# A hybrid decoder layer: weights of the merge stage cast in DRAM during the loop, memory tokens normed in the loop

**Profiler page.** The page is one execution under the profiler, slowest core; times in us unless marked ns, Lnnn a source line. Parts: engine busy times, 40 slices in busy tenths (PEclk is TensorE's granted clock), DMA queues, the critical chain, the costliest instruction groups (busy, mean ns, idle before and its releaser), DMA issues.

```text
span 1906.2 us, 40880 instructions; the slowest of 8 cores (1888.7 to 1906.2 us)
## 1 busy us (share of the span) xinstructions
PE 1495.0 (78%) x14686; PEld 1071.6 (56%) x14791; DVE 835.9 (44%) x1682; ACT 849.1 (45%) x1933; POOL 447.7 (23%) x583
## 2 busy tenths in 40 slices
PE   2777777777777773157999889984859999999997
PEld 2667666677667652135777677771324444444443
DVE  2566666666666653013444344431534444442111
ACT  1566666666666662134554445543841111112111
POOL 3222222222223213003443132232420000020222
PEclk9899999989999986577999899997979999999999
DMA  9500100000100008992443333305642221254332
GB/s 172 87 24 24 43 25 24 24 27 24 37 30 18 13 10 14 194 195 69 112 112 90 67 69 69 54 13 139 205 143 34 45 34 34 45 86 103 111 111 77
DMA packets 84965, 133.70 MB, mean 70 GB/s; under 512 B 11520, under 2 KB 54528, under 8 KB 84768
## 3 DMA queue, kind: packets, MB, share of 16 engines
q0 software_dynamic: 29232, 48.93, 16.7%
q1 hardware_dynamic: 55536, 82.15, 16.2%
HBM read 143.89 MB, written 36.10 MB: 94 GB/s over the span
## 4 chain that ended last, share of the span: by engine, by line
PE 60%; ACT 11%; DVE 9%; issue 7%; DMA 6%; SPq 5%; POOL 1%; DVEq 0%; ACTq 0%; POOLq 0%; another core or an unknown queue 0%
PE psb L2441 8%; PE psb L2427 8%; PE psb L2422 8%; PE psb L1693 8%; PE psb L1157 6%; PE psb L1707 3%; PE psb L713 2%; PE psb L658 2%; DMA wgd<-w_in 2%; PE psb L699 2%; SPq L1644 2%; PE psb L2284 2%; SPq L1632 1%; PE psb L1785 1%; ACT L848 1%
## 5 line engine op out<-in xcount | busy, mean ns | idle before, releaser
L1693 PE MATMUL psb<-sxn,wgate 128*128 128x256 bf16 x1536 | 211.0, 283 | 4.4 <-ACT mgth L1727 4.2
L2422 PE MATMUL psb<-hnT,wfi 128*128 128x512 bf16 (+1 forms) x847 | 173.0, 342 | 13.3 <-DMA wfi<-w_ffn_in 11.6
L2427 PE MATMUL psb<-hnT,wfi 128*128 128x512 bf16 (+1 forms) x880 | 175.9, 343 | 0.0
L1765 POOL TENSOR_TENSOR mgacc<-mgacc,mgterm 128x256 f32<-128x256 f32 (+1 forms) x144 | 98.0, 680 | 325.5 <-DVE mgterm L1751 316.4
L2453 ACT ACTIVATE fth<-psb 128x512 f32<-128x512 f32 (+1 forms) x110 | 57.5, 522 | 254.7 <-PE psb L2422 253.0
L1693 PEld LDWEIGHTS psb<-sxn,wgate 128*128 128x128 bf16 x1536 | 149.6, 101 | 30.7 <-issue 7.0
L2441 PE MATMUL psb<-wfo,actT 128*128 128x512 bf16 (+1 forms) x733 | 160.8, 379 | 0.8
L1727 ACT ACTIVATE mgth<-psb 128x256 f32<-128x256 f32 (+1 forms) x216 | 78.7, 365 | 154.6 <-PE psb L1693 147.5
L2478 DVE SCALAR_TENSOR_TENSOR fs<-fth,psb 128x512 f32<-128x512 f32 (+1 forms) x110 | 65.4, 594 | 169.1 <-ACT fth L2453 166.7
L1751 DVE SCALAR_TENSOR_TENSOR mgterm<-mgth,psb 128x256 f32<-128x256 f32 (+1 forms) x144 | 57.2, 397 | 185.6 <-ACT mgth L1727 140.6
L2422 PEld LDWEIGHTS psb<-hnT,wfi 128*128 128x128 bf16 x880 | 75.8, 98 | 95.4 <-issue 13.0
(11 more groups left out here) (365 smaller groups left out, 3017.6 us busy)
## 6 DMA issues: line engine op xcount, KB each, us to landing
wfi<-w_ffn_in POOLq DMA_DIRECT2D x22, 512.0 KB, 5.1
xt<-x_prompt SPq DMA_DIRECT2D x16, 512.0 KB, 4.8
oxt<-x_prompt SPq DMA_DIRECT2D x16, 512.0 KB, 4.3
h_spill<-hall SPq DMA_DIRECT2D x16, 512.0 KB, 5.2
fhx<-h_spill SPq DMA_DIRECT2D x16, 512.0 KB, 5.2
y_prompt<-fyt SPq DMA_DIRECT2D x16, 512.0 KB, 3.7
wgate<-w_gate POOLq DMA_DIRECT2D x8, 768.0 KB, 69.3
wfo<-w_ffn_out POOLq DMA_DIRECT2D x22, 256.0 KB, 20.2
```

The lines of the kernel that those rows point to most:

```text
L1693: ins = h.matmul(PS[par][:, 0:W], lhsT=wg[fc][:, k, b, :], rhs=xn_of(g, k), start=(k == 0), stop=(k == 7))
L1765: h.tensor_tensor(out=acc[i % 2][:, 0:W], in0=acc[i % 2][:, 0:W], in1=term[t % 2][:, 0:W], op=ALU.add).then_inc(e.up("g_ad"), 1)
L2422: ins = h.matmul(PS[2 * par][:, 0:W], lhsT=wb[:, k, 0, :], rhs=hnT[:, k, s0:s0 + W], start=(k == 0), stop=(k == 7))
L2427: ins = h.matmul(PS[2 * par + 1][:, 0:W], lhsT=wb[:, k, 1, :], rhs=hnT[:, k, s0:s0 + W], start=(k == 0), stop=(k == 7))
```

**Timings so far.**

- time, median of 3: 1910.12 us
- profiled execution, its own time: 1907.76 us
- its span, slowest core (core 2): 1906.2 us
- spans of the 8 cores: 1888.7 to 1906.2 us
- TensorE busy with matmuls: 1495.0 us, 78%
- ScalarE, VectorE, GpSimd busy: 849.1, 835.9, 447.7 us
- DMA, mean of the span: 70 GB/s
- granted clock, core 2: 0.912

**Computes.**

```python
xn = rmsnorm(x, g_pre_mix)
(hg_q, hg_f, hg_i, hg_gate, gdn_qkv, gdn_z, gdn_a, gdn_b,
 mem_q, gates) = _split_in(xn @ w_in)
...   # o_hg: gated linear recurrence; o_gdn: causal conv, gated delta rule
k, v = jnp.split(rmsnorm(mem, g_mem) @ w_mem_kv, 2, axis=-1)
s = jnp.einsum('bthd,bmhd->bhtm', mq, mem_k) * (MEM_HD ** -0.5)
o_mem = jnp.einsum('bhtm,bmhd->bthd', softmax(s), mem_v)
g_hg, g_gdn, g_mem = jnp.split(jax.nn.sigmoid(gates), N_BRANCH, axis=-1)
merged = g_hg * (o_hg @ w_br_hg) + g_gdn * (o_gdn @ w_br_gdn) + g_mem * (o_mem @ w_br_mem)
h = x + rmsnorm(merged @ w_out, g_post_mix)
gate, up = jnp.split(rmsnorm(h, g_pre_ffn) @ w_ffn_in, 2, axis=-1)
y = h + rmsnorm((jax.nn.silu(gate) * up) @ w_ffn_out, g_post_ffn)
```

**Change tried.** Four weight sets of the merge stage are cast from float32 to bf16 by DMAs from DRAM to DRAM, one in each of iterations 2 to 14 of the loop, and the merge stage loads the bf16 copies. The two tiles of memory tokens run through the loop's normalisation as tiles 17 and 18. SBUF places of the weights and of the buffer for keys and values change, and so do the waits in front of the loads. The stores of the convolution rows move up into iteration 15, and the samples' convolution rows are computed later in their tile. The loads of the first spilled tokens no longer wait for all stores of the loop.

```diff
+    wkv_c = nc.dram_tensor("wkv_cast", [128, 8, 1024], BF16).ap()
+    wq_c = nc.dram_tensor("wq_cast", [128, 8, 512], BF16).ap()
+    wbr_c = nc.dram_tensor("wbr_cast", [3, 128, 4, 1024], BF16).ap()
+    wg_c = nc.dram_tensor("wg_cast", [8, 128, 8, 3, 128], BF16).ap()
...
     def x_rows(n):
+        if n >= 17:
+            return mem_prompt[128 * n - 128 * 17:128 * n - 128 * 16, :], 128
...
     def a_pool(e, n):
-        if n < 16:
-            x_xs_pool(e, n + 1)
+        x_xs_pool(e, n + 1)
+        cast_pool(e, n)
...
+    def cast_pool(e, n):
+        if n == 2:
+            e.h.dma_start(out=wkv_c, in_=w_mem_kv.rearrange("(k p) c -> p k c", p=128)).then_inc(S["st_wkvc"], 16)
+        if n == 3:
+            e.h.dma_start(out=wq_c, in_=w_in_v[:, :, 4104:4616]).then_inc(S["st_wqc"], 16)
+        if 4 <= n < 7:
+            e.h.dma_start(out=wbr_c[n - 4],
+                          in_=(w_br_hg, w_br_gdn, w_br_mem)[n - 4].rearrange("(k p) c -> p k c", p=128)).then_inc(S["st_wbrc"], 16)
+        if 7 <= n < 15:
+            e.h.dma_start(out=wg_c[n - 7], in_=w_gate[n - 7]).then_inc(S["st_wgc"], 16)
+
+    def last_pe(e):
+        x_tr_pe(e, 18)
+        yield
+
+    def last_dve(e):
+        x_out_dve(e, 18)
+        yield
+
+    def last_pool(e):
+        x_xs_pool(e, 18)
+        early_weights_pool(e)
+        yield
...
     def loop_sp(e):
...
+            if n == 15:
+                e.wait_ge("a_ccv", 3)
+                # o_conv_p: 3 stores
+                e.wait_ge("a_cvo", 3)
+                # o_conv_s: 3 stores
             b_spill_sp(e, n)
...
-    def kv_pool(e):
-        e.wait_ge("a_pz", 17)
-        e.wait_ge("a_vbt", 17)
-        for k in range(8):
-            e.h.dma_start(out=wq[:, k, :], in_=w_in_v[:, k, 4104:4616]).then_inc(S["ld_wmq"], 16)
-        e.wait_ge("p_pq", 17)
-        e.wait_ge("p_pg", 17)
-        xn_spilled(e)
-        for k in range(8):
-            e.h.dma_start(out=wkv[:, k, :], in_=w_kv_v[:, k, :]).then_inc(S["ld_wkv"], 16)
-        for fc in range(2):
-            e.h.dma_start(out=wg[fc][:, :, :, :], in_=w_gate[fc]).then_inc(S["ld_wg%d" % fc], 16)
-        for b, wsrc in enumerate((w_br_hg, w_br_gdn, w_br_mem)):
-            e.h.dma_start(out=wbr[:, b, :, :], in_=wsrc.rearrange("(k p) c -> p k c", p=128)).then_inc(S["ld_wbr%d" % b], 16)
-        for fc in range(2, 8):
-            if fc == 6:
-                e.wait_ge("mn_xs", 2)
-            e.h.dma_start(out=wg[fc][:, :, :, :], in_=w_gate[fc]).then_inc(S["ld_wg%d" % fc], 16)
+    def early_weights_pool(e):
+        e.wait_ge("a_pz", 17)
+        e.wait_ge("st_wkvc", 16)
+        e.h.dma_start(out=wkv[:, :, :], in_=wkv_c).then_inc(S["ld_wkv"], 16)
+        e.wait_ge("st_wqc", 16)
+        e.h.dma_start(out=wq[:, :, :], in_=wq_c).then_inc(S["ld_wmq"], 16)
+        e.wait_ge("st_wgc", 128)
+        e.h.dma_start(out=wg[0][:, :, :, :], in_=wg_c[0]).then_inc(S["ld_wg0"], 16)
+
+    def kv_pool(e):
+        e.wait_ge("p_pq", 17)
+        e.wait_ge("st_wbrc", 48)
+        for b in range(3):
+            e.h.dma_start(out=wbr[:, b, :, :], in_=wbr_c[b]).then_inc(S["ld_wbr%d" % b], 16)
+        e.h.dma_start(out=wg[1][:, :, :, :], in_=wg_c[1]).then_inc(S["ld_wg1"], 16)
+        e.wait_ge("st_convs", 48)
+        e.h.dma_start(out=wg[2][:, :, :, :], in_=wg_c[2]).then_inc(S["ld_wg2"], 16)
+        loop_done(e)
+        e.wait_ge("m_pkv", 4)
+        e.wait_ge("st_convp", 48)
+        e.wait_ge("st_xn1", 16 * 6)
+        for fc in range(3, 8):
+            e.h.dma_start(out=wg[fc][:, :, :, :], in_=wg_c[fc]).then_inc(S["ld_wg%d" % fc], 16)
...
     def kv_pe(e):
         loop_done(e)
-        norm_pe(e, "mn_", m_bufs, m_tiles)
-        e.wait_ge("mn_out", 2)
-        e.wait_ge("ld_wkv", 128)
+        e.wait_ge("x_out", 19)
+        e.wait_ge("ld_wkv", 16)
...
     def kv_act(e):
         loop_done(e)
-        e.wait_ge("st_convs", 48)
-        e.wait_ge("st_oh1", 128)
-        e.wait_ge("st_og1", 128)
-        norm_act(e, "mn_", m_bufs, m_tiles)
...
     def mg_sp(e):
         loop_done(e)
-        spilled(e)
-        norm_sp(e, "mn_", m_bufs, m_tiles)
+        for name in ("xn0", "xn1", "og0", "og1", "oh0", "oh1"):
+            e.wait_ge("st_" + name, 32)
...
     # samples' state update, ScalarE, before the masked values of the first group
                 if u == 0:
                     e.wait_ge("m_z", 4)
-                    e.wait_ge("st_mk", 16)
-                    e.wait_ge("st_mv", 16)
-                    e.wait_ge("m_vsb", 2)
```

More of the change, by code:

```diff
@@ L288, in setup_act @@
         e.h.activation(out=rows[:, 8:16], in_=rows[:, 8:16], func=AF.Exp).then_inc(e.up("su_rows"), 1)
[L291 to L330, removed]
-            for k in range(8):
[L332 to L343, removed]
     x_tiles = [(x_prompt[128 * t:128 * t + 128, :], 128, 128 * t) for t in range(16)] + [(x_sample[:, :], 64, SEQ)]
-    m_tiles = [(mem_prompt[128 * t:128 * t + 128, :], 128, 128 * t) for t in range(2)]
@@ L365, in emit_program @@
     off_live = sb.off
-    xst = sb("xst", [128, 3 * 17], F32)
+    xst = sb("xst", [128, 3 * 19], F32)
     ccv = sb("ccv", [128, 12, 3], F32)
@@ L420, in emit_program @@
     ohs_2 = [sb("ohs%d" % i, [128, 512], BF16) for i in two]
-    cvo = Mem(nc, off_dead + 48 * 256)("cvo", [64, 1536], F32)
+    cvo = Mem(nc, off_dead)("cvo", [64, 1536], F32)
     OFF_SMP = sb.off
@@ L499, in x_rs_act @@
         e.wait_ge("x_sq", n + 1)
-        e.h.activation(out=xst[0:W, 17 + n:18 + n], in_=xst[0:W, n:n + 1], func=AF.Ln, scale=1.0 / D,
+        e.h.activation(out=xst[0:W, 19 + n:20 + n], in_=xst[0:W, n:n + 1], func=AF.Ln, scale=1.0 / D,
                        bias=EPS).then_inc(e.up("x_ln"), 1)
         e.wait_ge("x_ln", n + 1)
-        e.h.activation(out=xst[0:W, 34 + n:35 + n], in_=xst[0:W, 17 + n:18 + n], func=AF.Exp,
+        e.h.activation(out=xst[0:W, 38 + n:39 + n], in_=xst[0:W, 19 + n:20 + n], func=AF.Exp,
                        scale=-0.5).then_inc(e.up("x_rs"), 1)
@@ L508, in x_xs_pool @@
         e.wait_ge("x_rs", n + 1)
-        e.h.tensor_scalar(out=xs[n % 2][0:W, :], in0=xt[n % 2][0:W, :], scalar1=xst[0:W, 34 + n:35 + n], scalar2=None,
+        e.h.tensor_scalar(out=xs[n % 2][0:W, :], in0=xt[n % 2][0:W, :], scalar1=xst[0:W, 38 + n:39 + n], scalar2=None,
                           op0=ALU.mult).then_inc(e.up("x_xs"), 1)
@@ L526, in x_out_dve @@
         src = PSB[BANK["x", n]][:, 0:1024].rearrange("p (k t) -> p k t", k=8)[:, :, 0:W]
-        e.h.tensor_tensor(out=xc_3[n % 3][:, :, 0:W], in0=src, in1=bc_free(vc("g_pre_mix", 0, 8), W),
+        e.h.tensor_tensor(out=xc_3[n % 3][:, :, 0:W], in0=src, in1=bc_free(vc("g_mem" if n >= 17 else "g_pre_mix", 0, 8), W),
                           op=ALU.mult).then_inc(e.up("x_out"), 1)
@@ L715, in conv @@
             ins.then_inc(e.up("a_conv"), 1)
-        if smp:
-            for cb in range(3):
-                b = use(e, "cv%d" % cb, n)
-                for k in range(8):
-                    ins = h.matmul(b[0:64, :], lhsT=xc[:, k, 0:64], rhs=wgd[:, k, cb * 512:(cb + 1) * 512],
-                                   start=(k == 0), stop=(k == 7))
-                ins.then_inc(e.up("a_pcv"), 1)
         project(e, n, 2)
@@ L751, in a_pe @@
         yield
+        if smp:
+            for cb in range(3):
+                b = use(e, "cv%d" % cb, n)
+                for k in range(8):
+                    ins = h.matmul(b[0:64, :], lhsT=xc[:, k, 0:64], rhs=wgd[:, k, cb * 512:(cb + 1) * 512],
+                                   start=(k == 0), stop=(k == 7))
+                ins.then_inc(e.up("a_pcv"), 1)
         yield
-        if n < 16:
-            x_tr_pe(e, n + 1)
+        x_tr_pe(e, n + 1)
         yield
@@ L803, in silu @@
                          scale=0.5).then_inc(e.up("a_th"), 1)
[L805 to L809, removed]
         place_act(e, n, 2)
@@ L830, in a_act @@
         yield
-        if n + 2 <= 16:
-            x_sq_act(e, n + 2)
+        x_sq_act(e, n + 2)
         yield
@@ L835, in a_act @@
         yield
+        if smp:
+            for cb in range(3):
+                e.wait_ge("a_pcv", cb + 1)
+                h.activation(out=cvo[:, cb * 512:(cb + 1) * 512], in_=bank("cv%d" % cb, n)[0:64, :],
+                             func=AF.Copy).then_inc(e.up("a_cvo"), 1)
         yield
@@ L853, in a_act @@
             g_exp_act(e, n + 1)
-        if n + 2 <= 16:
-            x_rs_act(e, n + 2)
+        x_rs_act(e, n + 2)
         yield
@@ L932, in a_dve @@
         yield
-        if n < 16:
-            x_out_dve(e, n + 1)
+        x_out_dve(e, n + 1)
         yield
@@ L1393, in k_spill_sp, with loop @@
         e.h.dma_start(out=oh_d[n], in_=ohs_2[n % 2][:, :]).then_inc(S["st_oh%d" % (n % 2)], 16)
-    def loop(e, a, b, p, k):
+    def loop(e, a, b, p, k, last):
         weave(a(e, 0))
@@ L1400, in loop, with no_last @@
             weave(b(e, n), *lag, a(e, n + 1), p(e, n))
-        weave(p(e, 16), k(e, 15))
+        weave(last(e), p(e, 16), k(e, 15))
```

(109 more changed lines are left out.)

**Forecast.** The prediction took DMA to bound the kernel between the tile loop and the merge. Its terms, 53 + 12.9 - 3 = 63 us, took 1910 to 1847; it predicted 1850 us, range 1828 to 1876.

**Outcome.** The edit saved 1.4% of the run time.

| | before | after |
|---|---|---|
| time, median | 1910.44 us | 1883.05 us |
| profiled execution, its own time | 1907.76 us | 1881.69 us |
| its span, slowest core | 1906.2 us (core 2) | 1880.1 us (core 0) |
| granted clock of that core | 0.912 | 0.916 |
| DMA, mean of the span | 70 GB/s | 78 GB/s |

The ratio is 0.9859, with a 95% interval of 0.9847 to 0.9871: the kernel is 27 us faster. The forecast was 60 us. (The ratios leave out the executions in which the cores of one die ran at a lower granted clock; the medians count them.)

What follows compares the result with a forecast made beforehand.

Steps and rivals of the forecast that it cites:

- half the bytes to read for the weights: Between loop and merge: bf16 weights halve the bytes read, one of three things the change takes off the DMA-bound path.
- no norm of the memory tokens between the loop and their projection: After the loop: the token norm leaves the path to the projections of keys and values, helping them start near 752 us.
- the 63 expected: Whole kernel: 53 us from an earlier merge plus 12.9 from the pause, less 3 of added work, makes 63 us.
- the projections to keys and values would start at about 752 instead of 804.85 us: After the loop: weights requested before it ends and no token norm let these projections start at about 752 us.
- the 39.3 us from there to the merge would stay: From projections to merge: mostly a chain waiting on other engines, taken to keep its 39.3 us (844.18 - 804.85).
- the merge 53 us earlier: Start of the merge: near 791 us instead of 844.18, 53 us earlier, since the projections start earlier.
- the cost of the casts at nothing: In the loop: casts, some 37 MB read and written in over 500 us, fit into DMA engines 0.87 idle.
- moving about 200 GB/s: Between loop and merge: DMA engines taken as full throughout at about 200 GB/s (199 in 770 to 780 us).
- the forecast had 3 us: In the loop: two more tiles in the normalisation and DMA issues on GpSimd cost about 3 us.
- The 20 us put down for loading 3.9 MB of weights: At the loop's end: bf16 keys, values, queries and first gate block need 20 us at 200 GB/s, requested before it ends.
- The pause of 12.9 us: TensorE's stop before 866.13 us should go: gate blocks read in half the time, masked values not waiting for key/value stores.
- The way to a loss that the forecast named: Loop: 13 casts each cost 6 us, late stores delay weight loads; gain 15, loss 78, 1973 us; slower by over 2%: 0.04.

**Why the prediction was wrong.**

The forecast was 1850 us in a range of 1828 to 1876, and the time is 1883. The direction was right, and so were the parts of the mechanism that it named: half the bytes to read for the weights, and no norm of the memory tokens between the loop and their projection. 36 us of the 63 expected did not come. The step that failed is that the projections to keys and values would start at about 752 instead of 804.85 us, and that the 39.3 us from there to the merge would stay. Together they were to bring the merge 53 us earlier. On the slowest core it did not move (844.78 against 844.18 us); in the mean of the eight cores it came 4 us earlier.

**The main cause.** The loop ended 32 us later, and a new wait of 24.3 us, for the first normed tokens that the loop had stored in DRAM, came behind the projections; together they used up the 57 us between the last matmul of the loop and the projections that the change had freed. The forecast had put neither into its sum. In the mean of the eight cores it was 22 us and 22 us. In parts, on the slowest cores:

- The loop falls 10 us behind in one tile (4 to 10 over the eight cores). A tile load requested behind the first cast, that of the key and value weights to bf16 in DRAM (4 MB read in one DMA), lands after 18.5 us instead of 4.5. With that cast in two halves the step was as short as before and the kernel 11 us faster. The forecast put the cost of the casts at nothing, from the mean DMA share of 0.13; a mean does not see one load waiting behind one transfer.
- The stall before the last projection of the loop grew from 4.9 to 17.2 us. It comes from the stores of the prompt's last convolution rows: 4,608 single values of 4 bytes. They took 34 and 50 us to land in the two runs where the trace shows it; in the first of them the DMA engines were full while about 1 GB/s moved. Without these stores the stall is 4.9 us, the key and value weights land after 10.5 us instead of 37.8, and the kernel is 27 us faster. The stores were there before: between 730 and 750 us the kernel before has DMA shares of 1.56 and 1.50 at 1 and 3 GB/s. The forecast had read the engines there as moving about 200 GB/s, and it did not ask what filled them. Leaving them out of the kernel before made it 20 us faster.
- The tail of the loop has about 9 us more work, where the forecast had 3 us. From one and the same GpSimd instruction in the last tile, that of the sample tokens, to the last-but-one group of projections it takes 43.0 us instead of 32.0, with these stores and without them; 1.7 us of it had been won in the tile before. The samples' convolution rows (5.4 us of matmuls) moved into this stretch, and the second tile of memory tokens brings 1.1 us of transposes and a wait of 2.8. This is read from the traces; no run takes it away alone.
- The tokens of the first merge group come 24.3 us late, so that the 39.3 us became 64.2. With the branch and gate weights requested only after the tokens the wait is 5.7 us and the kernel 20 us faster; without the single-value stores it is 3.1 us. So it takes both. But with both present and the first cast in halves, four of the eight cores waited for only 2.8 to 4.3 us, and what decides between the long and the short wait stays open.

That makes 32 us for the later end of the loop (10 + 12 + 9, and rounding) and 25 for the longer way to the merge. The 20 us put down for loading 3.9 MB of weights were also too few, 38 to 41 us, but the weights were there when the loop ended, so this cost nothing by itself.

With the three that were tried taken away together (the cast in halves, the weights after the tokens, the single-value stores left out) the kernel ran at 0.9666 of the kernel before; of 1910.44 us that is 1846.6, where the sum had said 1847. That agreement is partly luck, because leaving out the stores also takes away a cost of 20 us that the kernel before had.

**What was right.** The pause of 12.9 us went, as forecast. It had been TensorE waiting for ScalarE's masked values, and ScalarE for the store of the new memory values, which SyncE could issue only after 30.6 us at the store ahead of it. After the change the two stores are issued at 824 and 825 us and land after 7 us, before the masked values are computed (849.7). So by the trace the old wait would have cost nothing there, and what ended the pause is that the stores are no longer late; no run tries the two apart. The merge stage as a whole became 21.1 us shorter on core 0 (460.0 to 438.9 us), of which the pause on that core was 14.8. TensorE waited for no gate or branch weight in that stage in either kernel. In the 26 us from 844 to 870, TensorE is busy 23.8 us at a granted clock of 0.92 on the slowest core, where it was 12.8 us at 0.70. The rest of the 21.1 us was not traced to a cause. The way to a loss that the forecast named, casts that cost every iteration 6 us, did not come near: 12 of 13 casts cost the loop nothing.

**The margin.** The range of 48 us allowed for small errors in each term. It had no room for a new wait of 24 us behind a step that was called fixed.

**What to carry to other kernels.**

When a change removes a long wait for DMA, list what else is requested in the same 50 us, in each queue's order, before counting the wait as won in full: here the next wait was for tokens that stood behind such traffic. Look also at windows of 10 us of the kernel before, and not at one window for the whole stretch. Judge a background transfer by its length against the slack of the loads behind it, not by the mean share: one DMA of 4 MB read cost the loop 10 us on the slowest core, the same bytes in two halves under 1. A store of 18 KB in single values took 34 to 50 us to land, where one of a megabyte took 5.1; look for many packets under 512 B where the engines are full and the GB/s near zero.

**What the runs showed that was not expected.**

- The single-value stores of the prompt's convolution rows slow the compute engines, not only the DMA. When they were moved into the middle of the loop, a run of 32 matmuls without any open dependence came in six pieces with gaps, ScalarE and VectorE stood idle for 5 to 6 us at a time with no releaser that the profile knows, and one tile took 63.6 us instead of 42.7. That these stores are the cause is shown: the long tile came where they were moved, and the stall at the loop's end went. That instructions are what came late is only argued, from the gaps marked "issue" and from the instruction queue's share of time (1.7% against 0.6%); no run isolates it.
- These stores cost about 20 us in both other places too: the kernel before was 20 us faster without them, and in the middle of the loop one core lost 21 us (14 to 21 over the eight). Where they met the requests at the loop's end it was 27, good to about 4.
- With the DMA engines full, loads that cast float32 to bf16 moved some 200 GB/s as the profile counts them (199 in 770 to 780 us before), and plain loads of bf16 328 GB/s.
- The granted clock is 0.5, the lower of the two levels, through most of the 28 us of attention for the first merge group, in which TensorE waits most of the time. The clock comes back only once the merge runs: 1.00 in 850 to 860 us. The change did not alter that part, 27.9 us after and 26.1 before.
